# Experts of a hybrid trunk on one core: rows and inner rows turned by VectorE in 32x32 blocks instead of by TensorE through PSUM

## The chip, the cores and the metric

The kernel runs on one core of a Trainium2 chip. A time is the device time of one execution in microseconds (us); lower is better. All tensors are float32.

## The reference

One layer of a trunk is computed for 128 context tokens and 512 latent tokens of width 2048: modulation, norms, three token mixers and an output projection, and then an expert-choice feed-forward. Only the last matters here:

```
def expert_choice_ffn(h, w_router, w_gate, w_up, w_down):
    cap = CAPACITY_FACTOR * T // N_EXPERTS
    aff = jax.nn.softmax((h @ w_router).astype(jnp.float32), axis=-1)
    g, idx = lax.top_k(jnp.swapaxes(aff, 1, 2), cap)
    xs = jax.vmap(lambda hb, ib: hb[ib])(h, idx)
    hid = jax.nn.silu(xs @ w_gate) * (xs @ w_up)          # per expert
    y = (hid @ w_down) * g
    ...                                                    # added back at the rows idx
```

There are 16 experts. Each takes 64 latent and 16 context tokens, 80 rows in all. An expert's weights are w_gate and w_up (2048 x 1024 each) and w_down (1024 x 2048): 24 MiB, all of which has to come from HBM once.

## The kernel before

The program is a row of blocks, each with one instruction stream per engine and a barrier behind it. The last three are `block_select` (top-k, and the first weight loads), `block_experts` (the 16 experts, where the whole change lies) and `block_final` (norm and output).

**Weights.** SP loads them in pieces of 1 MiB into a ring of 12 slots (`load_expert`, tile `experts_ring`): 16 pieces of gate and up for an expert (`GU`), and 8 of down (`DN`). Piece n waits until piece n - 12 has been used (`slot_used`). The first 12 pieces are issued in `block_select`. So up to 12 pieces are in flight, landed or in use, and the order of the pieces is fixed: gate/up(0), then for e = 1 to 15 gate/up(e) and down(e - 1), and down(15).

**TensorE** computes gate and up of expert e (`gate_up`), then down of expert e - 1 (`down`). The stationary operands are the turned rows `xe` (128 channels x 80 rows, for 16 groups of channels) and the turned inner rows `hidt` (8 groups). The 80 rows are cut into 32, 32 and 16, so that four matmuls with 512 columns each lie beside each other in the array; the text calls such four "a set". A piece takes 6 sets.

**Turning.** `turn_rows` turns the 80 gathered rows `xg` by 16 transposes against the identity into PSUM, 12 ahead of `down` and 4 in its middle. ScalarE and VectorE copy them into `xe` (`take_rows`). `turn_hidden` does the same with `hid` by 8 transposes behind `down`, and `take_hidden` copies them into `hidt`.

**GpSimd** gathers the rows of expert e + 1 from HBM (`scratch_h`) into the one buffer `xg` by an indirect DMA once `xg` has been turned, and adds the finished rows `y` of expert e - 1 to the result in HBM by another (`scatter`).

**Beside it.** After `gate_up(e)` ScalarE applies SiLU and copies a part of up out of PSUM, VectorE multiplies gate, up and the router's weight (`hidden`). After `down(e - 1)` both copy the result into `y` (`outputs`).

The order of each engine is written out by hand; experts 2 to 14 are a loop in the instruction streams of SP, PE, ACT and DVE.

Of the kernel before, what the change touches and what calls it, by code (L numbers as in the profile page):

```python
# [1970 lines left out]

def block_experts(nc, tok, gate, h2_d, ident, weights, ring, slot_in, ffn_d):

# [5 lines left out]
    PER = GU + DN  # L1979
    M = CAPS + CAPP  # L1980
    GROUPS = (slice(0, 32), slice(32, 64), slice(64, M))
    with ExitStack() as ctx:
# [34 lines left out]
        @block.gpsimd  # L2017
        def _(pool):

            def gather(e):  # L2020
                if e:
                    pool.wait_ge(x_turned, 3 * e)
                pool.indirect_dma_start(out=xg[:], out_offset=None, in_=h2_rows,
                                        in_offset=bass.IndirectOffsetOnAxis(ap=tok[:, e:e + 1], axis=0)).then_inc(x_in, 16)

            def scatter(e):
                pool.wait_ge(y_act, e + 1)
                pool.wait_ge(y_dve, e + 1)
# [12 lines left out]
            pool.wait_ge(added, 16 * NE)

        @block.tensor
        def _(pe):
# [3 lines left out]

            def turn_rows(e, part):

                if part == 0:
                    pe.wait_ge(x_in, 16 * e + 16)
                    if not isinstance(e, int) or e >= 2:
                        pe.wait_ge(ht_act, e - 1)
                        pe.wait_ge(ht_dve, e - 1)
                for b, k0, k1 in (((6, 0, 6), (7, 6, 12)), ((6, 12, 16),))[part]:
                    if part:
                        pe.wait_ge(x_act, 2 * e + 1)
                    for k in range(k0, k1):
                        tr = pe.transpose(ps[:, b, (k - k0) * M:(k - k0 + 1) * M], xg[:, (k // 2) * 256:(k // 2 + 1) * 256].rearrange("m (p two) -> m two p", two=2)[:, k % 2, :], ident[0:M, 0:M])  # L2060
                    tr.then_inc(x_turned, 1)
# [16 lines left out]

            def turn_hidden(e):
                pe.wait_ge(hid_done, 2 * e + 2)  # L2080
                if not isinstance(e, int) or e < NE - 1:
                    pe.wait_ge(x_act, 2 * e + 4)
                    pe.wait_ge(x_dve, e + 2)
                for h in range(2):
                    for i in range(4):
                        tr = pe.transpose(ps[:, 6 + h, i * M:(i + 1) * M], hid[:, (4 * h + i) * P:(4 * h + i + 1) * P], ident[0:M, 0:M])
                    tr.then_inc(h_turned, 1)

            def down(e, n0, it, between=None):
                pe.wait_ge(ht_act, e + 1)  # L2090
                pe.wait_ge(ht_dve, e + 1)
                if not isinstance(e, int) or e:
                    pe.wait_ge(y_act, e)
                    pe.wait_ge(y_dve, e)
                for k in range(8):
# [7 lines left out]
                    mm.then_inc(slot_used, 1)  # L2103
                    if k == 3 and between:
                        between()

            turn_rows(0, 0)
            turn_rows(0, 1)
            gate_up(0, 0, None)
            turn_rows(1, 0)  # L2110
            turn_rows(1, 1)
            turn_hidden(0)
# [12 lines left out]
            down(NE - 2, base + GU, None)  # L2125
            turn_hidden(NE - 1)
            down(NE - 1, base + PER, None)
# [5 lines left out]
        def _(act):  # L2133

            def take_rows(e, part):
                act.wait_ge(x_turned, 3 * e + 1 + 2 * part)
                k0, k1 = ((0, 6), (12, 16))[part]
                nc.scalar.copy(xe[:, k0:k1, :].rearrange("p k c -> p (k c)"), ps[:, 6, 0:(k1 - k0) * M]).then_inc(x_act, 1)  # L2138

            def hidden(used):  # L2140
                act.wait_ge(slot_used, used)
                for h in range(2):
                    nc.scalar.activation(hid[:, h * 512:(h + 1) * 512], ps[0:M, 2 * h, :], ACT.Silu).then_inc(silu_done, 1)  # L2143
# [4 lines left out]
            def take_hidden(e):  # L2148
                act.wait_ge(h_turned, 2 * e + 1)
                nc.scalar.copy(hidt[:, 0:4, :].rearrange("p k c -> p (k c)"), ps[:, 6, 0:4 * M]).then_inc(ht_act, 1)  # L2150

# [8 lines left out]

            take_rows(0, 0)
            take_rows(0, 1)
            hidden(GU)
            take_rows(1, 0)
            take_rows(1, 1)
            take_hidden(0)

            def expert(e):
                hidden((e - 1) * PER + 2 * GU)
                take_rows(e + 1, 0)  # L2170
                take_rows(e + 1, 1)
                outputs(e - 1, (e - 1) * PER + GU + PER)
                take_hidden(e)

# [3 lines left out]
            base = GU + (NE - 2) * PER  # L2178
            hidden(base + GU)
            outputs(NE - 2, base + PER)  # L2180
            take_hidden(NE - 1)
            outputs(NE - 1, base + PER + DN)

        @block.vector
        def _(dve):

            def take_rows(e):
                dve.wait_ge(x_turned, 3 * e + 2)
                nc.vector.tensor_copy(xe[:, 6:12, :].rearrange("p k c -> p (k c)"), ps[:, 7, 0:6 * M]).then_inc(x_dve, 1)

            def hidden(e):
                nc.vector.tensor_copy(gcol[:], gate[:, bass.ds(e, 1)]).then_inc(g_ready, 1)
                dve.wait_ge(g_ready, e + 1)
                for h in range(2):
                    dve.wait_ge(silu_done, 2 * e + h + 1)
                    if h:
                        dve.wait_ge(up1_done, e + 1)
                    half = hid[:, h * 512:(h + 1) * 512]
                    nc.vector.scalar_tensor_tensor(half, half, gcol[:], up1[:] if h else ps[0:M, 1, :], ALU.mult, ALU.mult).then_inc(hid_done, 1)  # L2199

            def take_hidden(e):
                dve.wait_ge(h_turned, 2 * e + 2)
                nc.vector.tensor_copy(hidt[:, 4:8, :].rearrange("p k c -> p (k c)"), ps[:, 7, 0:4 * M]).then_inc(ht_dve, 1)

# [6 lines left out]

            take_rows(0)
            hidden(0)
            take_rows(1)
            take_hidden(0)

            def expert(e):
                hidden(e)
                take_rows(e + 1)
                outputs(e - 1, (e - 1) * PER + GU + PER)  # L2220
                take_hidden(e)

# [102 lines left out]
def trunk_experts(nc, a, s):  # L2325
# [8 lines left out]
    with ExitStack() as ctx:  # L2334
# [37 lines left out]
```

## Time and profile before

| | |
|---|---|
| median of 3 runs | 3476.05 us (3474.78 to 3476.16) |
| the profiled execution | 3473.13 us |
| its span, from the first to the last instruction | 3471.2 us |
| busy: PE, PEld | 2993.5 us (86%), 1748.9 us (50%) |
| busy: DVE, ACT, POOL | 1261.0 us (36%), 588.8 us (17%), 373.2 us (11%) |
| mean granted TensorE clock | 0.930 of 2.4 GHz |

PE is TensorE's matmuls, PEld its loads of stationary operands, DVE VectorE, ACT ScalarE, POOL GpSimd, SP the engine that issues the loads. The experts lie between about 2340 and 3417 us of the span. Shares over the whole span say little on them; the rows shown below are cut to that phase. The profiled execution is 2.9 us under the median.

### The profile page before, as it was taken

The page shows a single profiled execution, that of the slowest core. Times are in us where ns is not written, and L with a number is a line of the kernel's source. Part 1 is how long each engine was busy: PE and PEld are TensorE (multiplying, and loading weights), DVE is VectorE, ACT ScalarE, POOL GpSimd, SP SyncE. Part 2 cuts the span into 40 slices and gives each one's busy share as a digit, 9 for nine tenths or more (in the row PEclk, how much of TensorE's full clock was granted, in tenths as well). Part 3 has the DMA queues.
Part 4 walks back from the last instruction along what each step waited for, and adds up shares of the span by engine and source line. Part 5 has one row for each costly group of instructions (what it writes and reads, how often), then busy time and mean ns, then how long its engine had stood idle before and what let it go on. Part 6 is the DMA issues. An engine that isn't in the chain of part 4 may idle for free. (4 is left out here: it accounts for less than half of the span.)

```text
span 3471.2 us, 73390 instructions
## 1 busy us (share of the span) xinstructions
PE 2993.5 (86%) x32621; PEld 1748.9 (50%) x32621; DVE 1261.0 (36%) x2288; ACT 588.8 (17%) x1379; POOL 373.2 (11%) x424
## 2 busy tenths in 40 slices
PE   4899999997677888888884599938999999999992
PEld 1566676665466888888872244412333333333320
DVE  1676666773355655665543212130000000000003
ACT  2100000001343333333323111110110110110111
POOL 0100000000244322222300000000000000000000
PEclk8899999999698999999986799968999999999996
DMA  9575655553450000000006587749999999999996
GB/s 413 184 223 169 206 192 186 183 189 127 113 126 20 25 25 25 25 9 21 25 7 242 205 306 273 280 189 338 388 406 392 406 407 389 407 406 391 407 414 250
DMA packets 224773, 780.03 MB, mean 225 GB/s; under 512 B 55091, under 2 KB 119258, under 8 KB 155539
## 3 DMA queue, kind: packets, MB, share of 16 engines
q1 hardware_dynamic: 212082, 707.13, 53.4%
q0 software_dynamic: 12080, 69.17, 6.5%
q8 instruction: 201, 3.29, 0.4%
q14 instruction: 42, 0.34, 0.0%
q10 hardware_dynamic: 368, 0.10, 0.0%
HBM read 714.16 MB, written 62.18 MB: 224 GB/s over the span
## 5 line engine op out<-in xcount | busy, mean ns | idle before, releaser
L2074 PE MATMUL ex_ps<-experts_ring,ex_xe 128*32 128x512 f32 (+1 forms) x4608 | 667.0, 596 | 0.9 <-ACT ex_xe L2138 0.5
L2076 PE MATMUL ex_ps<-experts_ring,ex_xe 128*32 128x512 f32 (+1 forms) x1536 | 666.9, 596 | 0.0
L2074 PEld LDWEIGHTS ex_ps<-experts_ring,ex_xe 128*32 128x32 f32 (+1 forms) x4608 | 179.1, 106 | 462.6 <-issue 460.4
L472 DVE SCALAR_TENSOR_TENSOR pj_macc<-pj_mring,head_cond_t,pj_macc 128x1024 f32<-128x1024 f32 x240 | 297.1, 1280 | 182.2 <-DMA pj_mring<-in_w_ada 182.2
L2100 PE MATMUL ex_ps<-experts_ring,ex_hidt 128*32 128x512 f32 (+1 forms) x2304 | 337.1, 595 | 2.2 <-ACT ex_hidt L2150 2.2
L2102 PE MATMUL ex_ps<-experts_ring,ex_hidt 128*32 128x512 f32 (+1 forms) x768 | 336.9, 595 | 0.0
L545 PE MATMUL pj_ps<-head_hT,head_ring_in 128*128 128x320 f32 x1104 | 312.1, 435 | 6.5 <-DVE head_hT L445 4.1
L545 PEld LDWEIGHTS pj_ps<-head_hT,head_ring_in 128*128 128x128 f32 x1104 | 210.7, 191 | 96.5 <-DVE head_hT L445 6.5
L2199 DVE SCALAR_TENSOR_TENSOR ex_hid<-ex_hid,ex_gcol,ex_ps 80x512 f32<-80x512 f32 x16 | 11.9, 743 | 657.8 <-ACT ex_hid L2143 657.8
L1821 PE MATMUL om_ps<-w_out_ring,om_ot 128*128 128x512 f32 x520 | 235.3, 612 | 0.0
L545 PE MATMUL pj_ps<-pj_t,pj_s 128*128 128x320 f32 x736 | 211.7, 442 | 7.1 <-DVE pj_t L451 7.1
L2100 PEld LDWEIGHTS ex_ps<-experts_ring,ex_hidt 128*32 128x32 f32 (+1 forms) x2304 | 86.7, 106 | 221.9 <-issue 217.3
L545 PEld LDWEIGHTS pj_ps<-pj_t,pj_s 128*128 128x128 f32 x736 | 141.8, 194 | 73.6 <-issue 11.1
L1821 PEld LDWEIGHTS om_ps<-w_out_ring,om_ot 128*128 128x128 f32 x520 | 101.3, 197 | 125.9 <-issue 125.9
L2076 PEld LDWEIGHTS ex_ps<-experts_ring,ex_xe 128*32 128x32 f32 (+1 forms) x1536 | 161.6, 106 | 0.0
L1287 PE MATMUL rw_rot<-rw_tt,rw_xm 64*64 64x64 f32 x3200 | 135.2, 219 | 4.8 <-DVE rw_xm L1510 4.8
L1287 PE MATMUL rw_rot<-rw_tm,rw_sc 64*64 64x64 f32 x3200 | 132.7, 223 | 0.2 <-DVE rw_tm L1513 0.2
L2031 POOL DMA_INDIRECT scratch_ffn<-ex_y,experts_tok x16 | 23.0, 1440 | 967.1 <-ACT ex_y L2158 967.1
L430 ACT COPY pj_stage<-pj_ps 128x320 f32<-128x320 f32 x23 | 9.8, 426 | 684.5 <-PE pj_ps L545 684.5
L2143 ACT ACTIVATE ex_hid<-ex_ps 80x512 f32<-80x512 f32 x32 | 17.2, 588 | 634.7 <-PE ex_ps L2076 634.7
L2209 DVE COPY ex_y<-ex_ps 80x512 f32<-80x512 f32 x16 | 11.0, 687 | 305.1 <-PE ex_ps L2102 305.1
L1287 PEld LDWEIGHTS rw_rot<-rw_tt,rw_xm 64*64 64x64 f32 x3200 | 115.0, 135 | 6.9 <-DVE rw_xm L1510 6.9
(363 smaller groups left out, 4530.8 us busy)
## 6 DMA issues: line engine op xcount, KB each, us to landing
experts_ring<-in_w_gate SPq DMA_DIRECT2D x128, 1024.0 KB, 17.2
experts_ring<-in_w_up SPq DMA_DIRECT2D x128, 1024.0 KB, 19.1
experts_ring<-in_w_down SPq DMA_DIRECT2D x128, 1024.0 KB, 18.2
w_out_ring<-in_w_out SPq DMA_DIRECT2D x65, 1024.0 KB, 7.0
pj_mring<-in_w_ada SPq DMA_DIRECT2D x64, 1024.0 KB, 9.4
head_ring_in<-in_w_in SPq DMA_DIRECT2D x23, 2048.0 KB, 7.9
ada_ring<-in_w_ada SPq DMA_DIRECT2D x16, 2048.0 KB, 19.6
scratch_z<-pj_stage POOLq DMA_DIRECT2D x19, 640.0 KB, 8.1
```

Of the source, the lines that this page charges most:

```text
L472: a = nc.vector.scalar_tensor_tensor(acc, w, scalar, acc, ALU.mult, ALU.add)
L545: mm = pe.matmul(bank(name, b)[:, 0:TH], a[:, k, :], h[:, k, :], start=(k == 0), stop=(k == KH - 1))
L1287: mm = pe.matmul(out[rows], lhs[rows], rhs[rows], start=start, stop=stop, **kw)
L1821: mm = pe.matmul(ps[:, banks(t) + h, :], ot[:, t % 2, k, :], w[:, h * 512:(h + 1) * 512], start=(k == 0), stop=(k == KD - 1))
L2031: pool.indirect_dma_start(out=ffn_rows, out_offset=bass.IndirectOffsetOnAxis(ap=tok[:, e:e + 1], axis=0), in_=y[:], in_offset=None, comput ...
L2074: pe.matmul(ps[rows, bank, :], xe[:, k, rows], cols, start=(k == 0), stop=(k == KD - 1))
L2076: mm = pe.matmul(ps[96:96 + rows.stop - rows.start, bank, :], xe[:, k, rows], up[:, g1], start=(k == 0), stop=(k == KD - 1))
L2100: pe.matmul(ps[rows, 3 + c, :], hidt[:, k, rows], w[:, c * 512:(c + 1) * 512], start=(k == 0), stop=(k == 7))
L2102: mm = pe.matmul(ps[96:96 + rows.stop - rows.start, 3 + c, :], hidt[:, k, rows], w[:, 3 * 512:4 * 512], start=(k == 0), stop=(k == 7))
L2143: nc.scalar.activation(hid[:, h * 512:(h + 1) * 512], ps[0:M, 2 * h, :], ACT.Silu).then_inc(silu_done, 1)
L2199: nc.vector.scalar_tensor_tensor(half, half, gcol[:], up1[:] if h else ps[0:M, 1, :], ALU.mult, ALU.mult).then_inc(hid_done, 1)
L2209: nc.vector.tensor_copy(y[:, 512:1024], ps[0:M, 4, :])
```

## The change

TensorE no longer turns anything. VectorE does it with its own transposing instruction, which turns blocks of 32 x 32, and writes straight into `xe` and `hidt`. A 128-channel group takes four blocks of partitions (q) and the 80 rows, now padded to 96 (`MP`), three blocks (g): 12 instructions, each on 32 partitions with 16 blocks of 32 columns for `xe` or 8 for `hidt`. GpSimd first fills the rows 64 to 95 of `xg` and `hid` with zeros. The copies by ScalarE and VectorE out of PSUM are gone, and so are the waits on them. `xe` has one buffer, so the rows of expert e + 1 are turned when `gate_up(e)` has ended (`slot_used`).

```
-        xg, y = sb("xg", [M, D]), sb("y", [M, D])
-        xe, hidt = sb("xe", [P, KD, M]), sb("hidt", [P, 8, M])
-        hid, up1 = sb("hid", [M, DE]), sb("up1", [M, 512])
+        xg, y = sb("xg", [MP, D]), sb("y", [M, D])
+        xe, hidt = sb("xe", [P, KD, MP]), sb("hidt", [P, 8, MP])
+        hid, up1 = sb("hid", [MP, DE]), sb("up1", [M, 512])
...
             def gather(e):
                 if e:
-                    pool.wait_ge(x_turned, 3 * e)
+                    pool.wait_ge(x_turned, e)
...
+            nc.gpsimd.memset(xg[CAPS:MP, :], 0.0).then_inc(padded, 1)
+            nc.gpsimd.memset(hid[CAPS:MP, :], 0.0).then_inc(padded, 1)
+            pool.wait_ge(padded, 2)
             gather(0)
             gather(1)
...
             def gate_up(e, n0, it):
-                pe.wait_ge(x_act, 2 * e + 2)
-                pe.wait_ge(x_dve, e + 1)
+                pe.wait_ge(x_turned, e + 1)
...
             def expert(e):
                 gate_up(e, GU, e - 1)
-                turn_rows(e + 1, 0)
-                down(e - 1, 2 * GU, e - 1, between=lambda: turn_rows(e + 1, 1))
-                turn_hidden(e)
+                down(e - 1, 2 * GU, e - 1)
...
         @block.vector
         def _(dve):
...
+            def blocks(dst, src, done):
+
+                for g in range(MP // 32):
+                    for q in range(4):
+                        tr = nc.vector.transpose(dst[32 * q:32 * q + 32, :, 32 * g:32 * g + 32], src(g, q))
+                tr.then_inc(done, 1)
+
+            def turn_rows(e, used):
+                dve.wait_ge(x_in, 16 * e + 16)
+                if used is None:
+                    dve.wait_ge(padded, 2)
+                else:
+                    dve.wait_ge(slot_used, used)
+                blocks(xe, lambda g, q: xg[32 * g:32 * g + 32, :].rearrange("m (k p two) -> m k two p", two=2, p=P)[:, :, :, 32 * q:32 * q + 32], x_turned)
+
+            def turn_hidden(e):
+                dve.wait_ge(hid_done, 2 * e + 2)
+                blocks(hidt, lambda g, q: hid[32 * g:32 * g + 32, :].rearrange("m (k p) -> m k p", p=P)[:, :, 32 * q:32 * q + 32], h_turned)
...
-            take_rows(0)
+            turn_rows(0, None)
             hidden(0)
-            take_rows(1)
-            take_hidden(0)
+            turn_rows(1, GU)
+            turn_hidden(0)
```

What each engine issues shows in the following rows. First DVE from the start of `block_experts` to the end of expert 1, before (L2189 and L2203 copy turned rows out of PSUM, L2199 is `hidden`, L2209 and L2210 are `outputs`):

```order
L2189 COPY ex_xe<-ex_ps 128x480
L2192 COPY ex_gcol<-experts_gate 80x1
L2199 SCALAR_TENSOR_TENSOR ex_hid<-ex_hid,ex_gcol,ex_ps 80x512
L2199 SCALAR_TENSOR_TENSOR ex_hid<-ex_hid,ex_gcol,ex_up 80x512
L2189 COPY ex_xe<-ex_ps 128x480
L2203 COPY ex_hidt<-ex_ps 128x320
L2192 COPY ex_gcol<-experts_gate 80x1
L2199 SCALAR_TENSOR_TENSOR ex_hid<-ex_hid,ex_gcol,ex_ps 80x512
L2199 SCALAR_TENSOR_TENSOR ex_hid<-ex_hid,ex_gcol,ex_up 80x512
L2189 COPY ex_xe<-ex_ps 128x480
```

The same stretch of DVE in the changed kernel (its L2142 is the transposing instruction in `blocks`, L2165 is `hidden`):

```order
L2142 STREAM_TRANSPOSE ex_xe<-ex_xg 32x16x32 x12
L2158 COPY ex_gcol<-experts_gate 80x1
L2165 SCALAR_TENSOR_TENSOR ex_hid<-ex_hid,ex_gcol,ex_ps 80x512
L2165 SCALAR_TENSOR_TENSOR ex_hid<-ex_hid,ex_gcol,ex_up 80x512
L2142 STREAM_TRANSPOSE ex_xe<-ex_xg 32x16x32 x12
L2142 STREAM_TRANSPOSE ex_hidt<-ex_hid 32x8x32 x12
L2158 COPY ex_gcol<-experts_gate 80x1
L2165 SCALAR_TENSOR_TENSOR ex_hid<-ex_hid,ex_gcol,ex_ps 80x512
L2165 SCALAR_TENSOR_TENSOR ex_hid<-ex_hid,ex_gcol,ex_up 80x512
L2142 STREAM_TRANSPOSE ex_xe<-ex_xg 32x16x32 x12
```

Twelve transposes stand where one copy stood, in the same place behind `hidden`; TensorE's 16 transposes ahead of them are gone. Next DVE behind the loop, for the last expert, before (L2203 is its half of `take_hidden`):

```order
L2192 COPY ex_gcol<-experts_gate 80x1
L2199 SCALAR_TENSOR_TENSOR ex_hid<-ex_hid,ex_gcol,ex_ps 80x512
L2199 SCALAR_TENSOR_TENSOR ex_hid<-ex_hid,ex_gcol,ex_up 80x512
L2209 COPY ex_y<-ex_ps 80x512
L2210 COPY ex_y<-ex_ps 32x512
L2203 COPY ex_hidt<-ex_ps 128x320
L2209 COPY ex_y<-ex_ps 80x512
L2210 COPY ex_y<-ex_ps 32x512
```

And in the changed kernel, where L2171 and L2172 are `outputs`:

```order
L2158 COPY ex_gcol<-experts_gate 80x1
L2165 SCALAR_TENSOR_TENSOR ex_hid<-ex_hid,ex_gcol,ex_ps 80x512
L2165 SCALAR_TENSOR_TENSOR ex_hid<-ex_hid,ex_gcol,ex_up 80x512
L2171 COPY ex_y<-ex_ps 80x512
L2172 COPY ex_y<-ex_ps 32x512
L2142 STREAM_TRANSPOSE ex_hidt<-ex_hid 32x8x32 x12
L2171 COPY ex_y<-ex_ps 80x512
L2172 COPY ex_y<-ex_ps 32x512
```

The inner rows of expert 15 are turned behind the copies of expert 14's result, and `down(15)` waits for all twelve. Last, POOL around its first gathers, in the changed kernel (L2023 is `gather`, L2031 `scatter`; before, the two rows MEMSET L2034 and L2035 are not there and the rest is the same):

```order
L2017 UNCONDITIONAL_BRANCH
L2034 MEMSET ex_xg 32x2048
L2035 MEMSET ex_hid 32x1024
L2023 DMA ex_xg<-scratch_h,experts_tok 80x2048 x3
L2031 DMA scratch_ffn<-ex_y,experts_tok 640x2048
L2023 DMA ex_xg<-scratch_h,experts_tok 80x2048
```

The two fills have moved in ahead of the first gather; the order of gathers and scatters is as it was.

## Rows read from the trace of the kernel before

**Rows 1.** Windows of 65 us: length, busy by engine, PEclk, DMA share, GB/s

```profile
2402.00:2467.00 65.00, 64.44 (x583) 20.38 (x585) 2.96 (x6) 4.66 (x9) 0.90 (x1) 0.97 0.96 376
3182.00:3247.00 65.00, 65.00 (x604) 20.28 (x596) 3.99 (x7) 6.55 (x12) 2.35 (x2) 1.00 1.01 401
```

**Rows 2.** DMA from 2605 to 3331.6 us: GB/s in 40 slices, queue q1

```profile
GB/s 353 421 423 385 383 423 421 349 421 422 408 367 422 422 348 417 422 422 345 423 421 378 393 420 423 344 421 421 396 373 423 421 347 423 421 423 348 422 423 385
q1 hardware_dynamic: 37893, 275.95, 92.9%
```

**Rows 3.** DMA from 2415 to 2465 us: loads, KB each, median us from issue to landing

```profile
experts_ring<-in_w_down SPq DMA_DIRECT2D x8, 1024.0 KB, 6.9
```

**Rows 4.** The same from 3240 to 3305 us

```profile
experts_ring<-in_w_up SPq DMA_DIRECT2D x8, 1024.0 KB, 26.6
```

**Rows 5.** Waits from 2340 to 3440 us: who waited for whom, us, times, longest

```profile
PE ex_ps L2074 <- DMA experts_ring<-in_w_up: 0.4, 1, 0.4
```

**Rows 6.** Timeline, SP at expert 1: two issues, each behind freed slots

```profile
2410.76 0.33 SPq L1914 DMA_DIRECT2D experts_ring<-in_w_gate  x1
2415.91 0.33 SPq L1914 DMA_DIRECT2D experts_ring<-in_w_gate  x1
```

**Rows 7.** Timeline: two scatters, and TensorE's 12 transposes of one expert

```profile
2472.43 1.50 POOL L2031 DMA_INDIRECT scratch_ffn<-ex_y,experts_tok  x1 [68.99 <-ACT ex_y L2158]
2537.65 1.43 POOL L2031 DMA_INDIRECT scratch_ffn<-ex_y,experts_tok  x1 [62.49 <-ACT ex_y L2158]
2902.57 1.66 PE L2060 MATMUL ex_ps<-experts_ident,ex_xg 80*128 80x80 f32 x12
```

**Rows 8.** Timeline, start of the experts

```profile
2340.72 0.97 POOL L2023 DMA_INDIRECT ex_xg<-scratch_h,experts_tok  x1 [29.83 <-POOLq L1921]
2350.75 2.54 PE L2060 MATMUL ex_ps<-experts_ident,ex_xg 80*128 80x80 f32 x16 [21.11 <-DMA ex_xg<-scratch_h,experts_tok]
2353.80 1.07 PE L2074 MATMUL ex_ps<-experts_ring,ex_xe 128*32 128x512 f32 x3 [0.52 <-ACT ex_xe L2138]
```

**Rows 9.** Timeline, between gate_up(0) and gate_up(1)

```profile
2398.06 1.08 ACT L2143 ACTIVATE ex_hid<-ex_ps 80x512 f32<-80x512 f32 x2 [43.01 <-PE ex_ps L2076]
2401.04 0.75 DVE L2199 SCALAR_TENSOR_TENSOR ex_hid<-ex_hid,ex_gcol,ex_up 80x512 f32<-80x512 f32 x1 [1.53 <-ACT ex_up L2145]
2403.51 0.80 PE L2074 MATMUL ex_ps<-experts_ring,ex_xe 128*32 128x512 f32 x3
```

**Rows 10.** A window behind that gap, columns as in rows 1

```profile
2404.00:2408.00 4.00, 4.00 (x28) 1.08 (x24) 0.16 (x2) 0.00 (x0) 0.00 (x0) 0.60 1.05 360
```

**Rows 11.** Groups by form, DVE: count, busy us, mean ns, idle before

```profile
L2199 DVE SCALAR_TENSOR_TENSOR ex_hid<-ex_hid,ex_gcol,ex_ps 80x512 f32<-80x512 f32 x16 | 11.9, 743 | 657.8 <-ACT ex_hid L2143 657.8
L997 DVE COPY at_pt<-at_ps_t 128x256 f32<-128x256 f32 x32 | 13.5, 421 | 6.2 <-PE at_ps_t L929 6.2
L472 DVE SCALAR_TENSOR_TENSOR pj_macc<-pj_mring,head_cond_t,pj_macc 128x1024 f32<-128x1024 f32 x240 | 297.1, 1280 | 182.2 <-DMA pj_mring<-in_w_ada 182.2
L469 DVE TENSOR_SCALAR pj_macc<-pj_mring,head_cond_t 128x1024 f32<-128x1024 f32 x16 | 11.3, 749 | 8.1 <-DMA pj_mring<-in_w_ada 8.1
```

**Rows 12.** The same, POOL

```profile
L1942 POOL MEMSET se_zero<- 128x2048 f32 x1 | 1.8, 1804 | 3.5 <-POOLq L1711 3.5
```

**Rows 13.** A load late in the phase, and the issue behind the pair used before it

```profile
experts_ring<-in_w_gate SPq DMA_DIRECT2D x1, 1024.0 KB, 23.5
...
3309.80 0.33 SPq L1914 DMA_DIRECT2D experts_ring<-in_w_gate  x1
...
3338.87 0.91 SPq L1914 DMA_DIRECT2D experts_ring<-in_w_down  x2
```

**Rows 14.** Timeline, between down(14) and down(15)

```profile
3379.80 0.77 PE L2086 MATMUL ex_ps<-experts_ident,ex_hid 80*128 80x80 f32 x8
...
3380.64 0.69 DVE L2210 COPY ex_y<-ex_ps 32x512 f32<-32x512 f32 x1
...
3382.80 0.62 PE L2100 MATMUL ex_ps<-experts_ring,ex_hidt 128*32 128x512 f32 x3 [2.23 <-ACT ex_hidt L2150]
```

More of the change, by code:

```diff
@@ L1969, in _, with block_experts @@
             pe.transpose(ps[0:ROWS, NE:2 * NE], top[:], ident[0:NE, 0:NE]).then_inc(turned, 1)
-def block_experts(nc, tok, gate, h2_d, ident, weights, ring, slot_in, ffn_d):
+def block_experts(nc, tok, gate, h2_d, weights, ring, slot_in, ffn_d):
     RING = len(slot_in)
@@ L1979, in block_experts @@
     PER = GU + DN
-    M = CAPS + CAPP
+    M, MP = CAPS + CAPP, 96
     GROUPS = (slice(0, 32), slice(32, 64), slice(64, M))
@@ L2021, in gather @@
                 if e:
-                    pool.wait_ge(x_turned, 3 * e)
-                pool.indirect_dma_start(out=xg[:], out_offset=None, in_=h2_rows,
+                    pool.wait_ge(x_turned, e)
+                pool.indirect_dma_start(out=xg[0:M, :], out_offset=None, in_=h2_rows,
                                         in_offset=bass.IndirectOffsetOnAxis(ap=tok[:, e:e + 1], axis=0)).then_inc(x_in, 16)
@@ L2047, in slot_ready @@
                 pe.wait_ge(slot_in[n % RING], 16 * (n // RING + 1) + (e * (16 * PER // RING) if e is not None else 0))
[L2049 to L2061, printed above, removed]
             def gate_up(e, n0, it):
-                pe.wait_ge(x_act, 2 * e + 2)
-                pe.wait_ge(x_dve, e + 1)
+                pe.wait_ge(x_turned, e + 1)
                 for j in range(KD // 2):
@@ L2077, in gate_up, with down @@
                     mm.then_inc(slot_used, 2)
[L2079 to L2091, printed above, removed]
+            def down(e, n0, it):
+                pe.wait_ge(h_turned, e + 1)
                 if not isinstance(e, int) or e:
@@ L2103, in down @@
                     mm.then_inc(slot_used, 1)
[L2104 to L2108, printed above, removed]
             gate_up(0, 0, None)
-            turn_rows(1, 0)
-            turn_rows(1, 1)
-            turn_hidden(0)
             def expert(e):
                 gate_up(e, GU, e - 1)
-                turn_rows(e + 1, 0)
-                down(e - 1, 2 * GU, e - 1, between=lambda: turn_rows(e + 1, 1))
-                turn_hidden(e)
+                down(e - 1, 2 * GU, e - 1)
             expert(1)
@@ L2125, in _ @@
             down(NE - 2, base + GU, None)
-            turn_hidden(NE - 1)
             down(NE - 1, base + PER, None)
@@ L2133, in _, with hidden @@
         def _(act):
[L2135 to L2140, printed above, removed]
+            def hidden(e, used):
                 act.wait_ge(slot_used, used)
+                if not isinstance(e, int) or e:
+                    act.wait_ge(h_turned, e)
                 for h in range(2):
-                    nc.scalar.activation(hid[:, h * 512:(h + 1) * 512], ps[0:M, 2 * h, :], ACT.Silu).then_inc(silu_done, 1)
+                    nc.scalar.activation(hid[0:M, h * 512:(h + 1) * 512], ps[0:M, 2 * h, :], ACT.Silu).then_inc(silu_done, 1)
                 for c in range(3):
@@ L2146, in hidden @@
                 up.then_inc(up1_done, 1)
-            def take_hidden(e):
-                act.wait_ge(h_turned, 2 * e + 1)
-                nc.scalar.copy(hidt[:, 0:4, :].rearrange("p k c -> p (k c)"), ps[:, 6, 0:4 * M]).then_inc(ht_act, 1)
             def outputs(e, used):
@@ L2159, in outputs @@
                 last.then_inc(y_act, 1)
[L2161 to L2165, printed above, removed]
-            take_hidden(0)
+            hidden(0, GU)
             def expert(e):
-                hidden((e - 1) * PER + 2 * GU)
-                take_rows(e + 1, 0)
-                take_rows(e + 1, 1)
+                hidden(e, (e - 1) * PER + 2 * GU)
                 outputs(e - 1, (e - 1) * PER + GU + PER)
-                take_hidden(e)
             expert(1)
@@ L2178, in _ @@
             base = GU + (NE - 2) * PER
-            hidden(base + GU)
+            hidden(NE - 1, base + GU)
             outputs(NE - 2, base + PER)
-            take_hidden(NE - 1)
             outputs(NE - 1, base + PER + DN)
@@ L2197, in hidden @@
                         dve.wait_ge(up1_done, e + 1)
-                    half = hid[:, h * 512:(h + 1) * 512]
+                    half = hid[0:M, h * 512:(h + 1) * 512]
                     nc.vector.scalar_tensor_tensor(half, half, gcol[:], up1[:] if h else ps[0:M, 1, :], ALU.mult, ALU.mult).then_inc(hid_done, 1)
-            def take_hidden(e):
-                dve.wait_ge(h_turned, 2 * e + 2)
-                nc.vector.tensor_copy(hidt[:, 4:8, :].rearrange("p k c -> p (k c)"), ps[:, 7, 0:4 * M]).then_inc(ht_dve, 1)
             def outputs(e, used):
@@ L2210, in outputs @@
                 nc.vector.tensor_copy(y[GROUPS[1], 3 * 512:4 * 512], ps[rows_at_three(1), 4, :]).then_inc(y_dve, 1)
-            take_rows(0)
+            turn_rows(0, None)
             hidden(0)
-            take_rows(1)
-            take_hidden(0)
+            turn_rows(1, GU)
+            turn_hidden(0)
             def expert(e):
                 hidden(e)
-                take_rows(e + 1)
+                turn_rows(e + 1, (e - 1) * PER + 2 * GU)
                 outputs(e - 1, (e - 1) * PER + GU + PER)
-                take_hidden(e)
+                turn_hidden(e)
             expert(1)
@@ L2228, in _ @@
             outputs(NE - 2, base + PER)
-            take_hidden(NE - 1)
+            turn_hidden(NE - 1)
             outputs(NE - 1, base + PER + DN)
@@ L2341, in trunk_experts @@
         block_select(nc, s["afft"], s["ident"], ident, weights, ring, slot_in, tok, gate, s["ffn"])
-        block_experts(nc, tok, gate, s["h2"], ident, weights, ring, slot_in, s["ffn"])
+        block_experts(nc, tok, gate, s["h2"], weights, ring, slot_in, s["ffn"])
     block_final(nc, s["x1"], s["ffn"], s["mod"], a["g_post_ffn"], a["y_prompt"], a["y_sample"])
```

7 lines of the change are left out of this document (2 added, 5 removed).

## The prediction, made before the changed kernel ran

> **What bounds the kernel now.** I read the windows of the expert phase first, then the DMA view of the same stretch, then the waits and the timeline at its two ends, because the change touches nothing outside.
>
> In the windows TensorE is busy for 65.00 of 65 us in mid-phase, at a granted clock of 1.00 [rows 1]. That looks like a TensorE bound, and taking 24 transposes per expert off it looks like a gain. The same rows show a DMA share of 1.01, so the loads have to be read as closely. TensorE frees a pair of 1 MiB pieces every 5.15 us while it only multiplies [rows 6]: 2.575 us a piece, 61.8 us for the 24 pieces of an expert. The scatters of successive experts stand 2537.65 - 2472.43 = 65.2 us apart [rows 7]; the other 3.4 us are turning.
>
> The loads: outside the dips the DMAs move 421 to 423 GB/s, slice after slice [rows 2], which is 1.0486 MB / 422 = 2.485 us a piece, 59.6 us an expert. Over the whole stretch q1 moves 275.95 MB in 726.6 us, 379.8 GB/s, which is 66.3 us for the 25.17 MB of an expert. The difference, 6.7 us per expert, is what the gather and the scatter take from the loads (the dips of the row). So the load stream needs 66.3 us per expert and TensorE 65.2: **the stream is already the slower of the two**, by 1.1 us. TensorE doesn't feel it because it began with a full ring. A load lands 6.9 us after its issue at expert 1 [rows 3], and 26.6 us after at expert 13 [rows 4]: the queue has been growing all along, and the cushion shrinking. By the waits, TensorE ran into it once, for 0.4 us [rows 5]. Near the end the cushion is small: the gate piece issued at 3309.80 lands at 3333.3, its partner one pace later at 3335.8, and their use begins at about 3338.7, when SP issues behind the pair before them [rows 13]. That leaves 2.9 us.
>
> **The change, part by part.**
>
> *Twelve transposes.* The trace has no transposing DVE instruction. For the 32x16x32 form (512 elements a partition) the nearest rows are 743 ns for 512 elements with two inputs, and for 1024 elements 749 ns (one SBUF input) and 1280 ns (two) [rows 11]. The bounds: half of 749 ns plus a little, 0.41 us, if it ran at the pace of the one-input row; and 1280 ns, if it took twice the time of a plain pass. I take 0.70 us, one element a step with nothing overlapping: 8.4 us for twelve, 8.5 with the semaphore. For the 256-element form I take 421 ns, the copy of 256 [rows 11]: 5.1 us for twelve, with bounds 3 and 9 us. The Trainium skill, Vector Engine (DVE) Microarchitecture Reference, section 3.8 The reshape front-end and per-opcode configuration, says that the transposing array sustains one element per cycle per lane. By that the 1280 ns end is out and 0.70 stands; no row here shows it.
>
> *Start of the phase.* The two fills stand ahead of gather(0) on GpSimd. 128x2048 took 1.80 us [rows 12]; the first has as many columns, the second half: 2.7, with waits 3.0 us. The gather is issued at 2340.72 and its rows are there at 2350.75; TensorE turns them and multiplies from 2353.80, 3.05 us later [rows 8]. Now 8.5 us lie there. TensorE starts 3.0 + 8.5 - 3.05 = 8.5 us later.
>
> *Between gate_up(0) and gate_up(1).* TensorE has no down() to do here, so nothing covers the turning. ScalarE starts at 2398.06, VectorE's last multiplication ends at 2401.79, 3.7 us later, and TensorE goes on at 2403.51, 5.45 us later [rows 9]. Now VectorE turns the rows behind that multiplication: 3.7 + 8.5 = 12.2 us. That is 6.8 us more. Sum so far: 15.3 us.
>
> *Experts 2 to 15.* TensorE's turning goes, 3.4 us per expert. VectorE's takes 3.7 + 8.5 = 12.2 us behind gate_up(e), in the 8 x 2.575 = 20.6 us of down(e - 1); turning the inner rows takes 1.5 + 5.2 us in the 41 us of gate_up. Both are hidden, so they cost nothing. The cover of the first is gone when an instruction takes over (20.6 - 3.7 - 0.1) / 12 = 1.40 us. ScalarE loses three copies, which nobody waits for. GpSimd's gather(e + 1) still stands behind scatter(e - 2) in its order, so gathers meet the loads where they did.
>
> *What the 3.4 us per expert are worth.* Once the load stream is full it sets the pace, and it doesn't change. At expert 1 it isn't full yet: loads land after 6.9 us [rows 3], and the window there has 376 GB/s against 401 later [rows 1]. So of the 15.3 us the first 3.4 are made up in expert 1, and the stream runs 11.9 us late from there to its last piece. TensorE at 61.8 us per expert eats its cushion in some five experts and then waits for loads, about once per expert around the gather and scatter. These waits can drop its clock: behind the gap at 2398 to 2403 it stood at 0.60 for 4 us [rows 10], 1.6 us lost. In mid-phase this hides in the waiting.
>
> *The end.* Today 2.9 us of cushion are left at the last dip; then there are none, so TensorE is late by 11.9 - 2.9 = 9.0 us, plus up to 1.6 us for a slow clock behind its last wait; I take 0.9, half. Between down(14) and down(15) TensorE turned the inner rows itself and went on after 3382.80 - 3379.80 = 3.0 us [rows 14]. Now VectorE first ends the copies of expert 14, at 3380.64 + 0.69, 1.5 us in [rows 14], then turns for 5.2 us: 6.7 us, 3.7 more, and 0.5 for a clock that stays low longer. Behind that nothing changes.
>
> **Sum:** 8.5 + 6.8 - 3.4 - 2.9 + 0.9 + 3.7 + 0.5 = +14.1 us. The profiled execution, 3473.1 us, would become 3487.2; the median of the runs is 2.9 us higher, so I predict 3490 us, 0.4% slower.
>
> **Rivals.** *TensorE is the bound, and the change is a gain.* For it: PE busy all the time, and one wait of 0.4 us. Then each of 14 experts gives 3.4 us back, 47.6, against 15.3 + 4.2 lost: -28 us, 3448. Against it: the growth from 6.9 to 26.6 us and 422 GB/s without a break. It would need loads that go faster when asked for sooner. The Trainium skill, DMA: Bandwidth & Descriptors, section Where 436 GB/s comes from, puts the ceiling at 435 GB/s. A piece would take 2.41 us, an expert with today's dips 64.6 us, and the result would be some 8 us under today's; the trace disagrees, its flat slices stay at 421 to 423. Chance of this side: 0.07.
>
> *VectorE's transposes are slow.* At 1.28 us for the long form and 0.72 for the short the start and the gap take 2 x 12 x 0.58 = 14 us more and the tail 3.6: about +31 us, 3507. Over 1.40 us each expert stalls TensorE by 12 times the excess, and over some 1.8 us (61.8 + 4.8 > 66.3) TensorE becomes the bound, so that at 2.4 us (twice the 1280 ns row less its fixed part) 14 experts add 14 x (61.8 + 12 - 66.3) = 105 us on top of about 45. For it: the read of the gathered rows goes in steps of two elements. Against it: no DVE row here is that slow per element. Chance 0.16.
>
> *It comes out within 0.2%* (7 us, which is about what a measurement of this kernel can tell from no change). With 0.41 us a transpose the start and gap lose 7 us of their 15.3 and the tail 2: +5 us, 3481. Fills that hide beside the weight loads would take off another 3. Chance 0.15.
>
> My forecast, +8 to +22 us, has the rest, 0.62; its own range is 3484 to 3498.
>
> **Numbers.** The range 3480 to 3506 goes from the fast transposes to nearly the price at 1.28 us. It leaves out the gain (0.07), some of the slow case (0.08) and the edge of the same case (0.04). Slower by over 0.2%: 0.62 + 0.16 = 0.78; within: 0.15; faster: 0.07.
>
> **What would show it.** The long form at 0.70 us and the short at 0.42; the first matmul of gate_up(0) at about 2362 and that of gate_up(1) near 2419; TensorE waiting for experts_ring from about expert 5 or 6 on, around 30 us in all; the queue's 66.3 us per expert unchanged; 6.7 us between down(14) and down(15). The forecast is wrong if the GB/s between the dips rises over 423, if the transposes stray from 0.70, or if gather and scatter take less than 6.7 us per expert once TensorE waits.

## The result: 0.4% slower, as forecast, and the profile after

| | before | after |
|---|---|---|
| median of 6 runs each, same chip | 3473.22 us (3470.94 to 3476.16) | 3485.94 us (3482.50 to 3491.09) |
| ratio | | 1.0037, interval 1.0024 to 1.0049 |
| profiled execution | 3473.13 us | 3486.40 us |
| span | 3471.2 us | 3484.4 us |

The change costs 12.7 us between the medians and 13.3 us between the profiled executions; the sum was +14.1 us. Of the distance from 3490 to 3485.94 a part is the kernel before itself, which took 2.8 us less in these runs than in the three shown ahead.

The page of the kernel after: the share of each engine, and in 40 slices of the span the busy tenths of PE and the granted clock.

```profile
span 3484.4 us, 72836 instructions
PE 2957.2 (85%) x32237; PEld 1752.5 (50%) x32237; DVE 1463.1 (42%) x2640; ACT 566.1 (16%) x1331; POOL 376.4 (11%) x426
PE   5899999997677888888874699927999999999992
PEclk8899999998698999999977799958999999999996
```

PE is busy 36 us less than the 2993.5 us before, and DVE 202 us more; the span is 13 us longer. The work did move, and the time TensorE was spared came back as waits. The waits of the whole phase (2340 to 3460 us; columns: total us, times, longest):

```profile
PE ex_ps L2062 <- DVE ex_xe L2142: 44.2, 2, 31.9
PE ex_ps L2062 <- DMA experts_ring<-in_w_up: 32.7, 11, 4.2
PE ex_ps L2077 <- DVE ex_hidt L2142: 6.9, 1, 6.9
```

[rows 5] had one wait for a load, 0.4 us. Now there are eleven, 32.7 us in all; and three waits for transposes that nothing covers: the start and the gap behind expert 0, which make up the first line, and the inner rows of expert 15. The 31.9 us of the start are not all the transposes' price: most of them are the gather, for which TensorE waited 21.11 us before the change too [rows 8].

The windows of the kernel after, columns as in [rows 1]: expert 1, a stretch while the cushion is eaten, and two from the stretch in which it is gone.

```profile
2415.00:2480.00 65.00, 63.52 (x580) 18.16 (x584) 16.61 (x29) 2.82 (x5) 0.90 (x1) 0.96 0.89 349
2545.00:2610.00 65.00, 65.00 (x608) 18.68 (x604) 19.69 (x37) 5.14 (x9) 4.45 (x4) 1.00 1.01 401
2870.00:2935.00 65.00, 60.96 (x556) 21.26 (x552) 13.94 (x23) 5.14 (x9) 0.12 (x1) 0.97 1.02 401
3195.00:3260.00 65.00, 64.04 (x600) 21.68 (x596) 16.58 (x29) 5.14 (x9) 2.35 (x2) 1.00 1.02 402
```

GB/s is what it was, 401, with TensorE busy for 65.00 us or for 60.96 us. The DMA view of the kernel after from 2640 to 3300 us, to be read beside [rows 2]:

```profile
GB/s 423 422 343 422 422 422 332 422 422 421 345 424 421 422 340 422 422 422 334 421 424 422 335 422 422 422 338 423 422 422 345 423 421 422 343 422 422 421 344 423
q1 hardware_dynamic: 34572, 251.76, 93.3%
```

251.76 MB in 660 us is 381.5 GB/s, or 66.0 us for an expert's 25.17 MB, against 66.3 before. The stretches between the dips are at 420 to 424 GB/s. The prediction had named anything over 423 as a sign against it, and three slices read 424; the mean of the whole stretch is the same, 381.5 against 379.8 GB/s, so the stream did not go faster when it was asked for more.

### The profile page after: what moved, and what is told of

It reads as the page before. It is cut to its first block and busy times, and to the rows that moved or that the text cites. A ratio compares the mean times of both kernels' runs of the same rounds, so it can differ in the third digit from the quotient of the medians.

```text
span 3484.4 us, 72836 instructions
## 1 busy us (share of the span) xinstructions
PE 2957.2 (85%) x32237; PEld 1752.5 (50%) x32237; DVE 1463.1 (42%) x2640; ACT 566.1 (16%) x1331; POOL 376.4 (11%) x426
## 5 line engine op out<-in xcount | busy, mean ns | idle before, releaser
L2062 PE MATMUL ex_ps<-experts_ring,ex_xe 128*32 128x512 f32 (+1 forms) x4608 | 678.1, 602 | 76.9 <-DVE ex_xe L2142 44.2
L2064 PE MATMUL ex_ps<-experts_ring,ex_xe 128*32 128x512 f32 (+1 forms) x1536 | 677.6, 602 | 0.0
L2062 PEld LDWEIGHTS ex_ps<-experts_ring,ex_xe 128*32 128x32 f32 (+1 forms) x4608 | 210.2, 107 | 530.0 <-issue 484.5
L2165 DVE SCALAR_TENSOR_TENSOR ex_hid<-ex_hid,ex_gcol,ex_ps 80x512 f32<-80x512 f32 x16 | 11.9, 744 | 614.0 <-ACT ex_hid L2107 614.0
L2077 PEld LDWEIGHTS ex_ps<-experts_ring,ex_hidt 128*32 128x32 f32 (+1 forms) x2304 | 105.3, 106 | 226.9 <-issue 219.0
L545 PEld LDWEIGHTS pj_ps<-pj_t,pj_s 128*128 128x128 f32 x736 | 142.0, 194 | 72.9 <-issue 11.2
L2064 PEld LDWEIGHTS ex_ps<-experts_ring,ex_xe 128*32 128x32 f32 (+1 forms) x1536 | 163.1, 107 | 0.0
L2142 DVE STREAM_TRANSPOSE ex_xe<-ex_xg 32x512 f32<-32x512 f32 x192 | 134.7, 702 | 25.4 <-DMA ex_xg<-scratch_h,experts_tok 23.0
L2031 POOL DMA_INDIRECT scratch_ffn<-ex_y,experts_tok x16 | 23.1, 1441 | 966.5 <-ACT ex_y L2118 966.5
## 6 DMA issues: line engine op xcount, KB each, us to landing
experts_ring<-in_w_up SPq DMA_DIRECT2D x128, 1024.0 KB, 27.6
```

Of the source, the lines that this page charges most:

```text
L545: mm = pe.matmul(bank(name, b)[:, 0:TH], a[:, k, :], h[:, k, :], start=(k == 0), stop=(k == KH - 1))
L2062: pe.matmul(ps[rows, bank, :], xe[:, k, rows], cols, start=(k == 0), stop=(k == KD - 1))
L2064: mm = pe.matmul(ps[96:96 + rows.stop - rows.start, bank, :], xe[:, k, rows], up[:, g1], start=(k == 0), stop=(k == KD - 1))
L2077: pe.matmul(ps[rows, 3 + c, :], hidt[:, k, rows], w[:, c * 512:(c + 1) * 512], start=(k == 0), stop=(k == 7))
L2142: tr = nc.vector.transpose(dst[32 * q:32 * q + 32, :, 32 * g:32 * g + 32], src(g, q))
```

## The experiments

Each ratio is to the kernel before on the same chip. "The phase" is the time from the first weight load's issue to TensorE's last matmul of the experts: 1098.3 us before, 1113.2 us after (+14.9); the rest of the program, which the change doesn't touch, took 1.7 us less. A phase is read from one profile of each kernel. A second profile of the changed kernel, on another chip, has 1111.9 us, so differences of about 1.3 us between phases say nothing. A ratio is the one on record, which can differ a little from the quotient of the two medians beside it.

**The two that undo the load stream's limit.** The change is kept whole (or not made at all), and the gathers of experts 2 to 15 and the scatters of experts 0 to 14 are each replaced by a plain DMA of 16 x 64 elements, so that next to nothing interrupts the loads. These kernels compute with stale rows and don't add those experts' results.

```
             def gather(e):
...
+                if e >= 2:
+                    pool.dma_start(xg[0:16, 0:64], h2_rows[0:16, 0:64]).then_inc(x_in, 16)
+                    return
...
+                if e < NE - 1:
+                    pool.dma_start(ffn_rows[0:16, 0:64], y[0:16, 0:64]).then_inc(added, 16)
+                    return
```

Put into the kernel before:

> The kernel before, but gathers from expert 2 on and scatters up to expert 14 are replaced by a plain DMA of 16 x 64 elements, so experts 2 to 15 compute on old rows and the result lacks them; the weights are loaded as before. Theory (TensorE paces it at 65.2 us per expert, the loads then need 59.6): 0 to -2 us, ratio 0.9995.

Measured: 3464.5 us against 3466.63, ratio 0.9999 (0.9989 to 1.0008); phase 1097.4 us. Its DMA view from 2605 to 3331.6 us:

```profile
experts_ring<-in_w_up SPq DMA_DIRECT2D x89, 1024.0 KB, 7.4
q1 hardware_dynamic: 38569, 280.86, 97.2%
```

280.86 MB in 726.6 us is 386.5 GB/s, 65.1 us an expert: TensorE's own pace of 65.2. Over the whole stretch the median load of up lands 7.4 us after its issue, about as long as it took early in the phase of the kernel before [rows 3]; the late loads of that kernel took 26.6 us [rows 4]. So in the kernel before the queue did grow because of gather and scatter, and TensorE's pace lay so close to the stream's that taking those away gains nothing.

Put into the changed kernel:

> The changed kernel with the same replacement of gathers (from expert 2) and scatters (up to 14) by a plain DMA of 16 x 64 elements. Theory (with the dips gone the loads need 59.6 us per expert, so TensorE at 61.8 is the bound, and its saving comes through): +8.3 + 6.8 + 4.0 + 0.5 - 14 x 3.35 = -27 us on the kernel before, ratio 0.992, and no wait for experts_ring. Rival (the loss is VectorE's or the clock's, not the loads'): +13 us as the changed kernel, ratio 1.0037.

Measured: 3436.93 us against 3466.63, ratio 0.9914 (0.9898 to 0.9931), 29.7 us under before; phase 1068.1 us. Against the kernel before with the same small DMAs it is 27.6 us faster (3464.5). Waits of that kernel from 2340 to 3460 us, all that TensorE has of 2 us or more:

```profile
PE ex_ps L2068 <- DVE ex_xe L2148: 43.9, 2, 31.6
PE ex_ps L2083 <- DVE ex_hidt L2148: 6.9, 1, 6.9
```

And one of its windows in mid-phase:

```profile
2900.00:2965.00 65.00, 65.00 (x608) 18.80 (x604) 18.11 (x32) 5.14 (x9) 0.96 (x2) 1.00 1.00 408
```

There is no wait for experts_ring left. The same change, with the same transposes at the same ends, gains 28 us where loads aren't the limit and costs 13 us where they are. That is the rival "TensorE is the bound", with its price of -28 us: right in its working, wrong on which resource is slower.

**One DMA of the two.** Both kernels have TensorE turn the rows at the two ends (the kernel described last) and one of the two edits above. The first has small gathers; its outputs lack what they would bring:

> The kernel with TensorE's turning at both ends, but gathers from expert 2 on are a plain DMA of 16 x 64 elements (experts 2 to 15 compute on old rows); scatters as before. Theory (gather and scatter each take about half of the 6.7 us per expert from the loads): the loads then need 62.9 us per expert, just over TensorE's 61.8; some 14 x 3.2 = 45 us less than with both ends, of which the last few are lost to TensorE's pace: ratio 0.986 on the kernel before. Rival (the scatter, which reads, adds and writes, takes nearly all of it): no gain over both ends, 0.998.

Measured: 3421.0 us against 3469.42, ratio 0.9862 (0.9846 to 0.9879), and no wait for experts_ring. The second has small scatters, and lacks 15 experts' results:

> The same, but scatters up to expert 14 are a plain DMA of 16 x 64 elements (the result lacks them), and gathers are as before. Theory: about the same, ratio 0.986. Rival (the scatter takes nearly all): TensorE becomes the bound, 14 x 4.3 = -60 us less than with both ends, ratio 0.981; and if the gather takes it, 0.998.

Measured: 3427.37 us, ratio 0.9874 (0.9858 to 0.9891). Its waits, from 2340 to 3460 us:

```profile
PE ex_ps L2088 <- DMA experts_ring<-in_w_up: 3.8, 4, 1.0
```

The queue's row from 2640 to 3258 us (ten experts of 61.8 us), first with the scatter alone left, then with the gather alone:

```profile
q1 hardware_dynamic: 34096, 248.33, 96.3%
```

```profile
q1 hardware_dynamic: 33843, 246.46, 97.6%
```

That is 401.8 and 398.8 GB/s, 62.6 and 63.1 us an expert, against the 59.6 us of undisturbed loads. The scatter takes 3.0 us of the loads' time and the gather 3.5, together 6.5 us, where the prediction read 6.7 from the kernel before and the kernel after has 66.0 - 59.6 = 6.4. The prediction named less than 6.7 as a sign against it; 0.2 to 0.3 us less leaves the load stream well above TensorE's 61.8. With only one of them the stream needs 0.8 or 1.3 us per expert more than TensorE's 61.8. The full ring covers that in the first kernel, and all but 3.8 us of it in the second.

**Exposed or hidden.** VectorE turns the rows a second time, into a spare tile `xd`, ahead of the turning that counts: 12 more transposes, once where the change leaves them uncovered and once where down() covers them.

```
-            def blocks(dst, src, done):
+            def blocks(dst, src, done, first=None):
...
-                for g in range(MP // 32):
+                for out, g in [(o, g) for o in ((first, dst) if first is not None else (dst,)) for g in range(MP // 32)]:
```

With `first=xd` for experts 0 and 1:

> The changed kernel, but for experts 0 and 1 VectorE turns the gathered rows twice, the first time into a tile that nobody reads; all else is the same. Theory (the turning at the start and behind gate_up(0) lies open, and the load stream is late by all of it): 2 x 8.6 us more than the changed kernel, so +28 to +32 us on the kernel before, ratio about 1.0085. Rival (the loss sits elsewhere, in the loop or at the tail, and the start hides behind the first 12 loads): no change, ratio 1.0037.

Measured: 3500.02 us against 3469.41, ratio 1.0091 (1.0077 to 1.0105); the phase is 1130.0 us, 16.8 more than after. Two times 12 transposes are 17.1 us: an uncovered transpose costs its full time. Its waits:

```profile
PE ex_ps L2063 <- DVE ex_xe L2143: 61.2, 2, 40.3
PE ex_ps L2063 <- DMA experts_ring<-in_w_up: 31.8, 11, 4.4
```

They went up by 17.0 us on the first line, and the second stayed: nothing of the further lateness is won back.

With `first=xd` in experts 3 to 15 instead:

> The changed kernel, but for experts 3 to 15 VectorE turns the gathered rows twice, the first time into a tile that nobody reads. 3.7 + 17.1 us then lie in the 20.6 us of down(e - 1). Theory (VectorE's work in the loop is covered, and the load stream sets the pace): +12 to +17 us on the kernel before, as the changed kernel, ratio 1.0035 to 1.005. Rival (TensorE waits for VectorE in the loop): 13 x 8.6 = 112 us more, ratio 1.036.

Measured: 3483.04 us against 3469.41, ratio 1.0042 (1.0028 to 1.0055); phase 1112.5 us. That is 156 more transposes, 111 us of VectorE's time, and no slower than the change itself within what can be told. Timeline of this kernel in mid-phase:

```profile
2977.76 0.75 DVE L2166 SCALAR_TENSOR_TENSOR ex_hid<-ex_hid,ex_gcol,ex_up 80x512 f32<-80x512 f32 x1 [1.59 <-ACT ex_up L2110]
2978.43 8.57 DVE L2143 STREAM_TRANSPOSE ex_xd<-ex_xg 32x512 f32<-32x512 f32 x12
2987.01 8.57 DVE L2143 STREAM_TRANSPOSE ex_xe<-ex_xg 32x512 f32<-32x512 f32 x12
```

And its waits:

```profile
PE ex_ps L2063 <- DVE ex_xe L2143: 50.7, 15, 32.1
PE ex_ps L2063 <- DMA experts_ring<-in_w_up: 22.9, 10, 3.6
```

3.7 + 17.1 = 20.8 us no longer quite fit into the 20.6 us of down(), and TensorE waits for VectorE in each expert, 6.5 us more in all. The waits for loads shrink by 9.8 us: a wait for one only takes the place of a wait for the other. The turning inside the loop costs nothing, as costed; its room is 20.6 - 3.7 - 8.6 = 8.3 us.

**The fills.** They move out of the way of gather(0), into `block_select`, behind the clearing of the result:

```
                 pool.dma_start(ffn_d[t], zero[:]).then_inc(out, 16)
+            nc.gpsimd.memset(xg[CAPS:96, :], 0.0).then_inc(zeroed, 1)
+            nc.gpsimd.memset(hid[CAPS:96, :], 0.0).then_inc(zeroed, 1)
+            pool.wait_ge(zeroed, 3)
```

> The changed kernel with the two zero fills moved ahead of the barrier, behind the five stores of zeros in the selection, where GpSimd waits for DMAs anyway. Theory: gather(0) is issued 3.0 us sooner and the load stream is on time by as much: +9 to +11 us on the kernel before, ratio 1.0029. Rival (the start is not on the path): unchanged, 1.0037.

Measured: 3479.39 us against 3469.41, ratio 1.0029 (1.0017 to 1.0041); phase 1109.6 us, 3.6 less than after. The step had 3.0 us. The ratio's interval still overlaps the change's own. The phase points the same way, by 2.3 us against the second profile of the changed kernel; that is near the scatter of 1.3 us, so the size is only roughly shown.

**The ends on TensorE.** The rows of experts 0 and 1 are turned by TensorE through PSUM as before, the fills are early, and VectorE keeps the rest. One kernel leaves the inner rows of expert 15 to VectorE, the other gives them to TensorE too:

```
+            turn_rows(0)
             gate_up(0, 0, None)
+            turn_rows(1)
...
             down(NE - 2, base + GU, None)
+            turn_hidden_pe(NE - 1)
             down(NE - 1, base + PER, None)
```

The start alone (without the line `turn_hidden_pe`):

> As the run with TensorE's turning at both ends, but the inner rows of expert 15 are turned by VectorE. Theory: that tail costs 3.7 to 4.5 us more, so -3 to 0 us on the kernel before, ratio 0.9995. Rival (the tail is covered by something behind it): as with both ends, 0.998.

Measured: 3464.44 us against 3466.63, ratio 0.9994 (0.9984 to 1.0003); phase 1097.7 us. Both ends:

> VectorE turns rows and inner rows in the loop as in the changed kernel, but TensorE turns them where nothing covers VectorE: the rows of experts 0 and 1 and the inner rows of expert 15, with the copies of before; fills ahead of the barrier. Theory (loads are the bound): the exposed 8.3 + 6.8 + 4 us are gone, and of the turning saved per expert only the 3.4 us of expert 1, the gap's 1 us and up to 2.9 us of cushion count: -4 to -8 us on the kernel before, ratio 0.998. Rival (TensorE is the bound in the loop): 14 x 3.4 us = -47 us, ratio 0.9865.

Measured: 3461.7 us against 3469.41, ratio 0.9980 (0.9971 to 0.9989); phase 1091.0 us. This kernel beats both; against before by 0.2%, little more than can be told. Its waits:

```profile
PE ex_ps L2085 <- DMA experts_ring<-in_w_up: 31.0, 14, 4.4
PE ex_ps L2104 <- ACT ex_hidt L2173: 2.2, 1, 2.2
```

Giving back the start and the gap (with the early fills) takes 15.5 us off the phase of the changed kernel, or 14.2 us on the same chip, and brings the time to that of before, so these two hold the loss, as the sum had it. The tail's share is the difference of the two kernels, 0.0014 or 4.9 us, where the traces of before and after have 4.0; the intervals overlap slightly, the two ran on different chips, and their phases differ by 6.7 us, more than the tail explains, so its size rests on the traces. The 31.0 us of waiting for loads are still there, in a kernel that is no slower than before: they cost nothing of their own, because the stream sets the pace.

**The changed kernel once more**, on another chip:

> The changed kernel once more, on the chip of these runs, to compare them with: +13 us on the kernel before, ratio 1.0037.

Measured: 3481.72 us against 3466.63, ratio 1.0041 (1.0027 to 1.0055); phase 1111.9 us.

## Why the prediction was right, and which terms missed, point by point

**The transposes.** The rows of the kernel after, by form: busy us, mean ns, idle before.

```profile
L2142 DVE STREAM_TRANSPOSE ex_xe<-ex_xg 32x512 f32<-32x512 f32 x192 | 134.7, 702 | 25.4 <-DMA ex_xg<-scratch_h,experts_tok 23.0
L2142 DVE STREAM_TRANSPOSE ex_hidt<-ex_hid 32x256 f32<-32x256 f32 x192 | 83.5, 435 | 2.9
```

702 and 435 ns, where the sum had 700 and 421. The rival of slow transposes falls with this line, and the fast case with it. By the Trainium skill, Vector Engine (DVE) Microarchitecture Reference, section 3.8 The reshape front-end and per-opcode configuration, the array sustains one element per cycle per lane; the trace fits that: 702 - 435 = 267 ns for 256 elements is 1.04 ns each, with some 168 ns on top, and VectorE's plain passes with two inputs have the same pace, 1280 - 743 = 537 ns for 512 elements, 1.05 each [rows 11].

**The start.** Timeline of the kernel after, from the barrier in front of the experts:

```profile
2338.92 1.80 POOL L2034 MEMSET ex_xg<- 32x2048 f32 x1 [29.25 <-POOLq L1921]
2340.66 0.95 POOL L2035 MEMSET ex_hid<- 32x1024 f32 x1
2341.90 0.98 POOL L2023 DMA_INDIRECT ex_xg<-scratch_h,experts_tok  x1 [0.29 <-POOL ex_hid L2035]
2351.67 8.57 DVE L2142 STREAM_TRANSPOSE ex_xe<-ex_xg 32x512 f32<-32x512 f32 x12 [23.01 <-DMA ex_xg<-scratch_h,experts_tok]
2360.30 1.07 PE L2062 MATMUL ex_ps<-experts_ring,ex_xe 128*32 128x512 f32 x3 [31.92 <-DVE ex_xe L2142]
```

GpSimd's first instruction behind the barrier to the first matmul: 21.38 us, against 2353.80 - 2340.72 = 13.08 us in [rows 8]. +8.3 us, where the step had 8.5. The barrier itself was passed 1.8 us earlier, which the change doesn't touch, so the matmul comes at 2360.30 and not at 2362, and that of gate_up(1) at 2416.48 and not at 2419.

**The gap behind expert 0:**

```profile
2404.23 1.08 ACT L2107 ACTIVATE ex_hid<-ex_ps 80x512 f32<-80x512 f32 x2 [64.02 <-PE ex_ps L2064]
2407.20 0.75 DVE L2165 SCALAR_TENSOR_TENSOR ex_hid<-ex_hid,ex_gcol,ex_up 80x512 f32<-80x512 f32 x1 [1.52 <-ACT ex_up L2109]
2407.87 8.56 DVE L2142 STREAM_TRANSPOSE ex_xe<-ex_xg 32x512 f32<-32x512 f32 x12
2416.48 1.06 PE L2062 MATMUL ex_ps<-experts_ring,ex_xe 128*32 128x512 f32 x3 [12.33 <-DVE ex_xe L2142]
```

2416.48 - 2404.23 = 12.25 us, against 5.45 in [rows 9]: +6.8 us, as in the sum.

**What 3.4 us per expert are worth.** SP issues a load when TensorE has freed its slot, so the issues of the same load in the two traces show how late TensorE is:

| load | expert being computed | before | after | later by |
|---|---|---|---|---|
| 12 | 0 | 2362.01 | 2368.18 | 6.2 |
| 28 | 1 | 2410.76 | 2423.72 | 13.0 |
| 60 | 2 | 2496.51 | 2506.12 | 9.6 |
| 96 | 3 | 2592.59 | 2596.34 | 3.8 |
| 120 | 4 | 2657.73 | 2658.76 | 1.0 |
| 220 | 9 | 2931.93 | 2937.45 | 5.5 |
| 316 | 13 | 3192.52 | 3202.79 | 10.3 |
| 383 | 15 | 3369.63 | 3379.63 | 10.0 |

The lateness melts by the 3.4 us per expert of the sum (it is 9.6 us at load 60 and 6.3 at load 84), down to 1.0 us. If TensorE were the bound it would go on down and end some 28 us early. It turns instead: the cushion is gone, the stream's pace holds, and the lateness climbs back to the stream's own. Readers can see the cushion go in the time from issue to landing. At 2430 to 2480 us, and at 3255 to 3320 us, in the kernel after:

```profile
experts_ring<-in_w_down SPq DMA_DIRECT2D x8, 1024.0 KB, 8.5
...
experts_ring<-in_w_up SPq DMA_DIRECT2D x8, 1024.0 KB, 29.3
```

This is where the sum was loosest. It had 11.9 us of lateness in the stream, 2.9 less for the cushion and 0.9 more for a slow clock: 9.9 us at the last load. Measured are 10.0 us between the traces, but the first weight load of the kernel after was issued 1.2 us earlier (2305.76 against 2306.98), so that 11.2 us is the number to compare. The steps ahead of it give 6.2 + 6.8 - 3.4 + 1.2 = 10.8 us. So the two terms for the cushion and the clock, -2.9 + 0.9 = -2.0 us in the sum, came out at +0.4 in this trace. In the second profile of the changed kernel the last load is 9.4 us late by the same count, where its steps give 10.3: -0.9. The cushion was mis-sized by 1 to 2.5 us; I can't split the miss between the cushion and the clock. The last wait for a load in the phase:

```profile
3279.82 0.88 PE L2062 MATMUL ex_ps<-experts_ring,ex_xe 128*32 128x512 f32 x3 [3.96 <-DMA experts_ring<-in_w_up]
```

It lies one expert ahead of the end, and at the last dip of the stream TensorE did not wait at all, where the prediction had it arrive without cushion. So TensorE came there later than the loads did. A wait of 3.96 us an expert earlier, with the low clock behind it, would account for that; no run isolates it.

**The tail.** Between down(14) and down(15), the kernel after:

```profile
3390.64 0.69 DVE L2172 COPY ex_y<-ex_ps 32x512 f32<-32x512 f32 x1
3391.36 5.37 DVE L2142 STREAM_TRANSPOSE ex_hidt<-ex_hid 32x256 f32<-32x256 f32 x12
3396.79 1.07 PE L2077 MATMUL ex_ps<-experts_ring,ex_hidt 128*32 128x512 f32 x3 [6.91 <-DVE ex_hidt L2142]
```

The last set of down(14) begins at 3389.29, so 7.5 us, against 3.5 us by the same count before (from 3379.26 to the 3382.80 of [rows 14]): +4.0 us, where the step had 3.7. The short transposes stand 0.45 us apart, not 0.42.

The sum had 0.5 us more, for a clock that stays low longer in down(15). From its first matmul to its last, before and after:

```profile
3382.80:3405.30 22.50, 22.50 (x192) 6.24 (x192) 0.00 (x0) 0.00 (x0) 1.21 (x1) 0.92 0.38 126
3396.79:3418.92 22.13, 22.13 (x192) 6.16 (x192) 0.00 (x0) 0.00 (x0) 0.00 (x0) 0.94 0.25 74
```

The clock fell in both, and down(15) took 0.4 us less after, not 0.5 more; in the second profile of the changed kernel it took 22.72 us. This term did not show.

**The sum as a whole.** The phase grew by 14.9 us, where the sum had 14.1. That it came so close is in part luck. The steps up to the end of expert 1 gave 10.8 us where the sum had 11.9; the cushion and the clock gave +0.4 where it had -2.0; the tail 4.0 where it had 3.7; and the last clock term -0.4 where it had +0.5. The misses are -1.1, +2.4, +0.3 and -0.9 us, and they nearly cancel. The path is what the runs bear out: a loss at the start, the gap and the tail, and a saving that the load stream takes back. TensorE's waits for loads, put at around 30 us from about expert 5 or 6 on, came to 32.7 us, the first of note at 2681 us, in expert 5.

## What to carry to other kernels

An engine that is busy 65.00 of 65 us need not be the bound. Here the time from a load's issue to its landing grew through the loop from 6.9 to 26.6 us, and stayed at 7.4 with the gathers and scatters out of the way: the queue was the slower of the two, the engine was living on its full buffers, and work taken off it came back as waits. Before moving work from one engine to another, count what the move exposes at the ends of the loop, where nothing covers it, at its full price, and keep the old way there. The lever for this kernel is the 6.7 us that gather and scatter take from the loads of each expert; with one of them out of the way, the transposes on VectorE in the loop and on TensorE at the ends ran 1.3% to 1.4% under before (both such runs left part of the computation out).

## What the runs showed of the hardware

- A gather of 80 rows (0.66 MB) cost a stream of 1 MiB loads 3.5 us of its time, and an accumulating scatter of as many rows 3.0 us.
- TensorE's granted clock fell behind some of the short waits for loads and not behind others. Windows of the kernel after, columns as before: behind waits of 4.06, 3.60 and 3.54 us, and behind the 6.9 us of the tail.

```profile
2685.70:2689.70 4.00, 3.99 (x24) 1.34 (x28) 0.00 (x0) 0.00 (x0) 0.00 (x0) 0.57 1.00 418
2817.80:2821.80 4.00, 3.98 (x40) 1.52 (x44) 0.00 (x0) 0.00 (x0) 0.00 (x0) 1.00 1.00 414
3148.10:3152.10 4.00, 3.99 (x20) 1.09 (x24) 0.00 (x0) 0.00 (x0) 0.00 (x0) 0.50 0.99 414
3396.70:3400.00 3.30, 3.21 (x20) 0.94 (x24) 0.03 (x1) 0.00 (x0) 0.00 (x0) 0.57 1.06 293
```

  The same holds for the rest of the eleven waits: behind those of 3.96, 4.04 and 4.17 us the next 4 us have 0.57 to 0.60, behind the five of 2.79 us or less 1.00. At 0.50 the clock stands at the lower of its levels, 1.2 GHz, and at 0.57 it does so for most of the window; a matmul takes 1.07 us there (the tail's row above) and 0.62 us at full clock [rows 14].
- Reading the gathered rows in steps of two elements cost the transposes nothing that shows: only the long form has the step, and 1.04 ns an element between the two forms is the pace of the plain two-input passes of [rows 11]. No run turned the same rows without the step.
